# The first sub's pool maps behind the second sub's pool channels, at each new tile of a two-layer trunk

**Profile.** The page is one execution under the profiler, slowest core; times in us unless marked ns, Lnnn a source line. Parts: engine busy times, 40 slices in busy tenths (PEclk is TensorE's granted clock), DMA queues, the critical chain, the costliest instruction groups (busy, mean ns, idle before and its releaser), DMA issues.

```text
span 5135.0 us, 71303 instructions; the slowest of 8 cores (5094.8 to 5135.0 us)
## 1 busy us (share of the span) xinstructions
PE 4877.9 (95%) x24317; PEld 2235.4 (44%) x24317; DVE 2384.0 (46%) x3858; ACT 1837.7 (36%) x3070; POOL 231.3 (5%) x309
## 2 busy tenths in 40 slices
PE   4788899999999999999999999999999999999998
PEld 2344444444444444444444444444444444444443
DVE  3523625536354363634446353553636445463543
ACT  3312514415143352524335142432524234251432
POOL 0000000100000000100001000000001000010000
PEclk8899889999999999999999999999999999999999
DMA  7697555312232211422133222232223212232121
GB/s 147 133 185 143 146 119 159 107 66 74 82 125 89 74 69 72 140 74 77 72 110 104 75 74 74 92 114 74 75 82 123 83 66 83 75 112 86 66 82 58
DMA packets 79117, 496.01 MB, mean 97 GB/s; under 512 B 9264, under 2 KB 10032, under 8 KB 27312
## 3 DMA queue, kind: packets, MB, share of 16 engines
q1 hardware_dynamic: 45824, 316.42, 17.9%
q0 software_dynamic: 26896, 130.99, 11.3%
q10 hardware_dynamic: 6048, 44.04, 2.2%
HBM read 482.87 MB, written 78.32 MB: 109 GB/s over the span
## 4 chain that ended last, share of the span: by engine, by line
PE 86%; DMA 5%; DVE 3%; ACT 2%; issue 2%; POOL 1%; DVEq 0%; ACTq 0%; POOLq 0%
PE ps L432 34%; PE ps L445 34%; PE ps L381 7%; PE ps L419 5%; PE ps L371 5%; DMA ring<-w_ff 2%; DMA ring<-w_ada 2%; ACT h L610 1%; DMA wb<-ring 1%; DVE tfs L1040 1%; DVE wsum L1012 1%; DVE tfn L901 1%; POOL Z L1401 1%; ACT L570 0%; DMA ring<-w_in 0%
## 5 line engine op out<-in xcount | busy, mean ns | idle before, releaser
L432 PE MATMUL ps<-h,ring 128*128 128x512 bf16 (+1 forms) x8704 | 1813.7, 371 | 24.8 <-DMA ring<-w_ff 20.1
L445 PE MATMUL ps<-Z,ring 128*128 128x512 bf16 (+1 forms) x8704 | 1808.9, 370 | 17.5 <-DMA ring<-w_ff 17.5
L673 ACT ACTIVATE tfr<-ps 128x512 f32<-128x512 f32 (+1 forms) x1088 | 618.0, 574 | 1956.0 <-PE ps L432 1917.9
L432 PEld LDWEIGHTS ps<-h,ring 128*128 128x128 bf16 x8704 | 821.9, 98 | 1008.5 <-issue 82.1
L445 PEld LDWEIGHTS ps<-Z,ring 128*128 128x128 bf16 x8704 | 820.8, 98 | 996.8 <-issue 61.3
L1072 DVE TENSOR_TENSOR Z<-tfr 128x512 bf16<-128x512 f32 (+1 forms) x1088 | 715.6, 664 | 976.0 <-ACT tfr L673 974.6
L1087 DVE SCALAR_TENSOR_TENSOR xs<-ps,mod,xs 128x512 f32<-128x512 f32 (+1 forms) x544 | 391.4, 723 | 1188.3 <-PE ps L445 1186.8
L584 ACT ACTIVATE sq<-xs 128x512 bf16<-128x512 f32 x640 | 374.2, 621 | 670.4 <-DVE xs L1087 389.5
L419 PE MATMUL ps<-Z,ring 128*128 128x512 bf16 (+1 forms) x2176 | 475.8, 378 | 25.7 <-DVE tfs L1040 14.9
L381 PE MATMUL ps<-h,ring 128*128 128x512 bf16 (+1 forms) x2176 | 456.9, 370 | 13.9 <-DMA ring<-w_in 13.9
L610 ACT ACTIVATE h<-tfn,mod,gm 128x512 bf16<-128x512 f32 (+1 forms) x544 | 403.0, 782 | 140.8 <-DVE tfn L901 138.0
(11 more groups left out here) (86 smaller groups left out, 1186.4 us busy)
## 6 DMA issues: line engine op xcount, KB each, us to landing
ring<-wb SPq DMA_DIRECT2D x294, 1024.0 KB, 4.8
wb<-ring ACTq DMA_DIRECT2D x42, 1024.0 KB, 11.2
ring<-w_ff POOLq DMA_DIRECT2D x32, 1024.0 KB, 15.9
y_d<-xs POOLq DMA_DIRECT2D x64, 512.0 KB, 4.7
xs<-x_d POOLq DMA_DIRECT2D x52, 512.0 KB, 8.2
ring<-w_ada POOLq DMA_DIRECT2D x24, 1024.0 KB, 23.8
xs<-x_d SPq DMA_DIRECT2D x12, 512.0 KB, 19.2
ring<-w_in POOLq DMA_DIRECT2D x6, 1024.0 KB, 36.5
```

Of the source, the lines that this page charges most:

```text
L432: ins = pe.matmul(p[:, :S.n], w[:, qd, i, k, :], h[:, k, S.s0:S.s0 + S.n], start=k == 0, stop=k == KD - 1)
L445: ins = pe.matmul(p[:, :S.n], w[:, i, c, :], hid[:, c, S.s0:S.s0 + S.n], start=c == 0, stop=c == 15)
L673: act.activation(out=tfr[j][:, :S.n], in_=ps[banks.of[key]][:, :S.n], func=AF.Relu).then_inc(t_relu.up(key), 1)
```

**Timings so far.**

- time, median of 3 runs: 5114.57 us (5109.95 to 5264.12)
- profiled execution, its own time: 5136.62 us
- its span on the slowest core: 5135.0 us
- spans of the eight cores: 5094.8 to 5135.0 us
- mean granted TensorE clock, by core: 0.974 to 0.982
- TensorE matmuls busy: 4877.9 us (95%)
- VectorE busy: 2384.0 us (46%)
- ScalarE busy: 1837.7 us (36%)
- GpSimd busy: 231.3 us (5%)

**Computes.**

```python
h = rms_norm(x, norm_mix_g) * (1.0 + sc1[:, None]) + sh1[:, None]
z = h @ w_in                                    # 1024 -> 1536: pool channels | u | v
a = z[..., :POOL_WIDTH]
u = gelu(z[..., POOL_WIDTH:POOL_WIDTH + SGU_WIDTH])
v = layer_norm(gelu(z[..., POOL_WIDTH + SGU_WIDTH:]), v_norm_g, v_norm_b)
# pool_mixer: trailing means over 2/4/8/16 frames minus the token, then a map per group
d = (pooled - a)
ya = jnp.einsum('blgc,gcd->blgd', d, w_pool) * scale
# spatial_gating, on chunks of 128 positions, 4 heads
yb = u * (tril(w_s) @ v + b_s)
x = x + g1[:, None] * (jnp.concatenate([ya, yb], axis=-1) @ w_out)
```

**Patch.** At l = 0 of the tiles 1 to 7 TensorE runs `ya(A)` after B's v and pool channels instead of ahead of them. ScalarE's scaling of its result moves behind B's v GELUs, a copies and v root, as it stands at l = 1 already. Tile 0 at l = 0 and all of l = 1 stay as they are. With the order of the groups the PSUM banks that they take change too.

```diff
@@ TensorE
-                if l == 0:
+                if first:
                     spatial(A, l)
                     ya(A, l)
                     v_groups(B, t, l)
                     au_groups(B, t, l, "a", 0, t_a, t_ae)
+                elif l == 0:
+                    spatial(A, l)
+                    v_groups(B, t, l)
+                    au_groups(B, t, l, "a", 0, t_a, t_ae)
+                    ya(A, l)
                 else:
                     v_groups(B, t, l)
                     spatial(A, l)
@@ ScalarE
-                if l == 0:
+                if t == 0 and l == 0:
                     ya_scale(A, l)
                 v_gelu(B, l)
                 a_copy(B, l)
                 v_root(B, l)
-                if l:
+                if t or l:
                     ya_scale(A, l)
                 for m in range(4):
                     u_gelu(B, l, m)
```

**Forecast.** TensorE was taken to bound the kernel, busy 4877.9 of 5135.0 us. Saving 5.3 us per start gave 37 us for seven, or 22 us if the clock fell; the forecast was 5081 us, range 5069 to 5098.

**Outcome.** Change in run time: -0.4%.

The changed kernel takes 5094.18 us; its ratio to the kernel before is 0.996, with a 95% interval of 0.9944 to 0.9977. It is faster by 0.4%, about 20 us of 5114.57, where 33.6 us (5114.57 to 5081) were forecast. The time lies inside the forecast range, near its upper end.

What follows compares the result with a forecast made beforehand.

Steps and rivals of the forecast that it cites:

- the pool maps' waits: At seven later tile starts, TensorE's first-sub pool maps wait for VectorE about 2.1 us twice each, longer at tile 4.
- The new wait: After the spatial matmuls, B's v channels need the last h from ScalarE; seven matmuls fit between, leaving 2.3 us per start.
- ScalarE's later scaling: On ScalarE, the scaling moves behind B's square root, 2.4 us ahead of u's GELUs; nothing counted for it.
- The 96 matmuls behind the wait: At full clock, 96 matmuls and four maps take 21.6 us, 23.9 with the wait, against 29.3: 5.3 us saved per start.
- the lesser case: At the tile starts the clock falls anyway: some ten matmuls take 0.43 us, 2.1 us come back each time, 22 remain.
- The strongest way to be slower: Later scaling and table loads delay GELUs of B's u, holding banks and sliding VectorE's stretch: gain eaten, about 5125 us.

**Why the prediction was right in direction and wrong in size.**

The main cause of the measured gain of 0.4%: at the seven starts of a later tile TensorE no longer stands idle for 36.6 us in all (mean of the cores), 31.8 us of it until VectorE has made the inputs of the first sub's pool maps, but for 17.1 us until ScalarE has written the second sub's last h. That is 19.5 us. The granted clock gave 6.1 us more back there and took 3.5 us in the output projections behind, together 22.1 us, and the kernel became about 20 us faster.

- *TensorE bounds the kernel there, and the pool maps' waits end on VectorE's trailing sums.* Right. Those waits, 25.5 and 5.7 us, are gone from the profile after.
- *The new wait is for h, 2.3 us for each start.* Right. It measured 2.2 us at most starts and 3.2 to 4.3 us at tile 4, where a new sequence begins; 17.1 us in all against 16.
- *ScalarE's later scaling costs nothing.* Right. Neither the u channels nor the first output group behind them waits in the profile after, and the output parts have no more idle time than before (17.8 us, and 18.2 us before).
- *The 96 matmuls behind the wait run at full clock, which makes 5.3 us for each start and 37 us for seven.* This is the step that failed, and the term that was mis-sized. It measured 25.6 us in the stretches (from the first spatial matmul to the first output matmul of a start), and 3.5 us were given back in the output parts behind them. The time before held matmuls at the lower clock, 16.4 us in all over seven starts, and the forecast counted all of it as gained: with the 19.5 us of idle time that makes 35.9 us. But 10.3 of the 16.4 us stayed. So about 2.3 us of the 5.3 us were the clock and not the move. With the waits of both kernels filled with spare matmuls, so that the clock stayed up in both, the stretch took 28.4 us before and 25.1 us after, 3.3 us apart, of which some 0.6 us are the spare matmuls' own: the move itself is worth 2.7 to 3.3 us for each start, 19 to 23 us for seven.
- *The clock may fall all the same, which leaves 22 us.* This stood in the prediction as the lesser case; the 33.6 us that it put in its forecast lie between 22 and 37, nearer to 37. The lesser case is what happened at 46 of 56 starts. In one of them, behind waits of 0.81 and 1.39 us with a single matmul between them, the granted clock was 0.66 over the next 5 us, and 25 matmuls took 7.24 us in place of 5.56. With ten spare matmuls in place of the idle time they took 5.56 us again, and the seven stretches fell from 187.0 to 177.2 us, though nothing came earlier and more was computed; the mean of the cores' spans fell by 7.3 us.
- *The strongest way to be slower, banks held up by the late GELUs of u and a sliding VectorE.* It did not happen; no wait for those banks shows.

The forecast's error was to take the clock's return for granted once the idle time had fallen by half. The trace of the kernel before had the warning in it: a granted clock of 0.51 behind two idle pieces of about 2 us with a single matmul between them. The Trainium skill, "TensorE: Matmul & The Clock Gate", in its section "A second HAM failure mode: psum-queue depth-cycling", says that frequent short idling between groups of matmuls can make the clock go down and up again; this trace agrees, with 0.81 and 1.39 us of waiting and a clock of 0.66.

What is left to gain lies in the same place. With the last five normalisations of the second sub ahead of three of the first sub's trailing sums on VectorE, and h ahead of three GELUs on ScalarE, the idle time was 0.6 us at most starts, the clock held, the stretch took 23.8 us and the ratio to the kernel before was 0.9921 (0.9897 to 0.9945). VectorE's reordering alone gave 24.3 us, ScalarE's alone 27.1 us, no gain: the first sub's sums, which the move had made less urgent, still stood ahead of the normalisations, which it had made urgent.

Open is what makes the clock fall at one start and not at another. In the output part, which takes 3.5 us more, the waits are the same (about 1.7 and 0.8 us), but the clock fell behind them at 29 of 56 starts, at 11 before, and it did so as well with the waits ahead of it filled. No run tells what decides it.

**What to carry to other kernels.**

A matmul measured at the lower clock must be priced by itself: split a stretch into idle time, work at full clock, and the excess, and count the excess as gained only if the new order leaves nearly no idle time there. When work is moved so that another input becomes the urgent one, move the engines that make that input too; the old order on VectorE alone cost 15 us of the seven stretches here (187.0 against 172.1). Spare matmuls in a wait are a cheap probe of what the clock costs; where they run over the wait, their own time has to be taken off (0.6 us of 28.4 here).

**What the runs showed of the hardware.**

The same two waits on the same core, 0.81 and 1.39 us with one matmul between them, were followed by a full clock at tile 1 and by the lower one at tile 6. With 2.2 us of waiting, and more at some starts, the clock held at 10 of 56; at 1.1 us (VectorE's reordering alone) it held at all starts of tiles 1 to 3 and 5 to 7 on seven of the eight cores. Where it fell, the matmuls of 512 columns come 0.43 us apart for a while, eight of the 25 behind the wait at tile 6, and 0.216 us apart at full clock. And adding work made a kernel faster: 18 added matmuls at each of seven starts, 0.9983 (0.9972 to 0.9993).
